# Turning the token rows of the next expert behind the down product instead of ahead of it

### Which function is being tuned?

```python
def hierarchical_moe(h, w_rg, b_rg, w_re, b_re, w_gate, w_up, w_down):
...
    hid = jax.nn.silu(jnp.einsum('td,edf->tef', hf, w_gate)) * jnp.einsum('td,edf->tef', hf, w_up)
    y = jnp.einsum('tef,efd->td', hid * gate[..., None].astype(hid.dtype), w_down)
```

### Which lines change?

In the cycle of each engine one step changes its place. On TensorE `down(k - 1)` comes ahead of `turn_rows(k + 1)`; on VectorE `evac_rows(k + 1)` comes last, behind `hidden(k)` and `y_half(k - 1)`. That holds for the written-out part (turns 2 and 3) and for the loop (turns 4 to 15), in both layers, since both run the same functions. Waits, buffers, transfers and all other engines stay as they are.

```diff
                 gate_up(0, 1, base + 2)
+                down(0, 0, base + 4)
                 turn_rows(0, 2)
-                down(0, 0, base + 4)
                 gate_up(0, 2, base + 5)
+                down(0, 1, base + 7)
                 turn_rows(0, 3)
-                down(0, 1, base + 7)
                 with pe.Fori(0, 6) as i:
                     for k in range(2):
                         b = base + 8 + 3 * k
                         gate_up(i, 3 + k, b)
+                        down(i, 2 + k, b + 2)
                         turn_rows(i, 4 + k)
-                        down(i, 2 + k, b + 2)
...
                 for k in (1, 2):
-                    evac_rows(0, k + 1)
                     hidden(0, k)
                     y_half(0, k - 1)
+                    evac_rows(0, k + 1)
                 with e.Fori(0, 6) as i:
                     for k in range(2):
-                        evac_rows(i, 4 + k)
                         hidden(i, 3 + k)
                         y_half(i, 2 + k)
+                        evac_rows(i, 4 + k)
```

### What does the profiler show before the change?

One profiled execution on the slowest core, in us unless ns is written; L12 is line 12 of the kernel. 1 busy time (PEld: TensorE's weight loads), 2 busy tenths in 40 slices (PEclk: granted clock), 3 DMA queues, 4 the chain that ended last, 5 costly groups with the idle time before them and its releaser, 6 DMA issues. The chain is left out here.

```text
span 1529.0 us, 22559 instructions
## 1 busy us (share of the span) xinstructions
PE 1249.9 (82%) x8931; PEld 1098.3 (72%) x8931; DVE 603.7 (39%) x1165; ACT 439.4 (29%) x1018; POOL 162.5 (11%) x129
## 2 busy tenths in 40 slices
PE   1899999987899963999951998857998982899990
PEld 1799999986899953888831998844334972788870
DVE  2312223339522241121116359869666333121215
ACT  4423244452212130000006443326544240000002
POOL 0300000005000002000011025553000002000002
PEclk9899999998999956999975999976998975899995
DMA  8572232220232205899982147663244102699975
GB/s 240 208 283 82 87 101 89 82 84 20 86 105 87 80 1 214 323 368 369 364 283 87 58 158 237 211 227 113 111 173 158 56 28 112 239 362 371 362 271 197
DMA packets 113408, 270.88 MB, mean 177 GB/s; under 512 B 11094, under 2 KB 69742, under 8 KB 105134
## 3 DMA queue, kind: packets, MB, share of 16 engines
q1 hardware_dynamic: 92768, 230.77, 42.6%
q0 software_dynamic: 9424, 33.13, 5.8%
q10 hardware_dynamic: 11142, 5.96, 1.4%
HBM read 225.43 MB, written 44.40 MB: 176 GB/s over the span
## 5 line engine op out<-in xcount | busy, mean ns | idle before, releaser
L999 PE MATMUL ps<-hT_parts,wh 128*128 128x260 f32 x1280 | 367.0, 287 | 0.0
L1145 PEld LDWEIGHTS ps<-U,ring 128*128 128x128 f32 x2048 | 237.3, 195 | 20.4 <-issue 20.4
L999 PEld LDWEIGHTS ps<-hT_parts,wh 128*128 128x128 f32 x1280 | 246.6, 193 | 0.0
L1145 PE MATMUL ps<-U,ring 128*128 128x128 f32 x2048 | 238.0, 278 | 5.9 <-DVE U L1604 5.9
L997 PE MATMUL ps<-x_parts,wh 128*128 128x260 f32 x768 | 220.0, 286 | 8.2 <-ACTq L764 7.3
L998 PE MATMUL ps<-x_parts,ring_parts 128*128 128x260 f32 x768 | 217.6, 283 | 0.0
L1366 DVE TENSOR_TENSOR ring_parts<-ring,wh 128x1024 fp32r<-128x1024 f32 x80 | 97.9, 1224 | 248.5 <-ACT wh L725 248.5
L997 PE MATMUL ps<-V_parts,wh 128*128 128x260 f32 x512 | 147.9, 289 | 7.6 <-DVE U_parts L1482 4.6
L997 PEld LDWEIGHTS ps<-x_parts,wh 128*128 128x128 f32 x768 | 145.7, 190 | 8.7 <-ACTq L764 7.5
L998 PE MATMUL ps<-V_parts,ring_parts 128*128 128x260 f32 x512 | 146.6, 286 | 0.0
L998 PEld LDWEIGHTS ps<-x_parts,ring_parts 128*128 128x128 f32 x768 | 145.6, 190 | 0.0
(11 more groups left out here) (249 smaller groups left out, 1674.9 us busy)
## 6 DMA issues: line engine op xcount, KB each, us to landing
ring<-in_w_e_gate SPq DMA_DIRECT2D x32, 1024.0 KB, 6.6
ring<-in_w_e_up SPq DMA_DIRECT2D x32, 1024.0 KB, 9.2
ring<-in_w_e_down SPq DMA_DIRECT2D x32, 1024.0 KB, 9.6
ring<-in_w_uv SPq DMA_DIRECT2D x24, 1024.0 KB, 5.6
U<-slots_dram SPq DMA_DIRECT2D x32, 512.0 KB, 7.1
slots_dram<-U SPq DMA_DIRECT2D x32, 512.0 KB, 10.1
ring<-in_cache_k SPq DMA_DIRECT2D x32, 512.0 KB, 4.4
ring<-in_cache_v SPq DMA_DIRECT2D x32, 512.0 KB, 5.1
```

The source lines that it names most:

```text
L999: ins = pe.matmul(to, wh[:, chunk % 2, c, :], rhs_l(c, half), start=False, stop=last and c == DC - 1)
L1145: ins = pe.matmul(ps[:, 2 + q, f * SLOTS:(f + 1) * SLOTS], w[:, c, (f % 2) * P:(f % 2 + 1) * P], xsT[:, q, c, :], start=c == 0, stop=c == ...
```

### How fast was the old version?

| | us |
|---|---|
| median of 3 runs | 1531.9 (1530.91 to 1532.7) |
| the profiled execution | 1530.91 |
| its span | 1529.0 |
| TensorE busy | 1249.9 (82%) |
| VectorE busy | 603.7 (39%) |
| ScalarE busy | 439.4 (29%) |
| GpSimd busy | 162.5 (11%) |
| mean granted TensorE clock | 0.896 |

### What did the forecast say?

The prediction took TensorE to bound the kernel, with transfers just keeping up. Pauses of 28 x 1.77 = 49.6 us, less 2 us at the first phase's tail, gave 47.6 us more: 1579.5 us, range 1569.5 to 1592.

### Faster or slower?

Change in run time: +2.8%.

The changed kernel takes 1573.57 us (median of 3 runs, 1571.46 to 1576.24) against 1531.9 us (1530.91 to 1532.7): ratio 1.0279, 95% interval 1.0262 to 1.0295, 41.7 us more. The profiled execution has a span of 1573.3 us against 1529.0, 44.3 us more. The forecast was 47.6 us more, 1579.5 us in a range of 1569.5 to 1592.

What follows compares the result with a forecast made beforehand.

Steps and rivals of the forecast that it cites:

- TensorE sets the pace, the transfers only keep up: Expert phases: TensorE has no hole in its 11.45 us cycle; DMA share falls towards 0.87, no new wait for transfers.
- Rival 3: Expert phases: TensorE has room, or the transfers carry the pace, so no difference, 1532 us; chance 0.03.
- The pause at each of 28 turns: Turns 2 to 15 in both expert phases lose the down product as cover: 28 x 1.77 = 49.6 us.
- Its size: Each pause ahead of gate and up costs 1.77 us: 1.69 from turn to product start, 0.08 in the product.
- The copy isn't late behind the half output: VectorE in the expert cycle: the half output is hidden by the turn with 0.2 us to spare, nothing added.
- Rival 2: VectorE is late: half output wholly ahead of the copy in series, 28 x 0.69 = 19 us more, 1599 us; chance 0.04.
- The tail of the first phase: Last store to gather: a little less queued ahead of that store, 2 us gained, bounds 0 and about 10 us.
- No fall of the clock: TensorE's granted clock in the expert phases stays at 1.00 behind pauses of 1.52 us, costing nothing.
- rival 1: TensorE's clock falls in the 28 pauses, 1.7 us each: 48 us more, 1627 us; chance 0.04.
- The sum: Whole kernel: 49.6 - 2 = 47.6 us more, 1579.5 us.

Runs made afterwards that it cites:

- The swap of the waits: The changed kernel, with TensorE in gate and up waiting for the gating product's signal first and the copy's signal last; 1572.54 us.
- TensorE's order alone: The kernel before with only TensorE's half of the diff, VectorE's code staying as before; 1577.05 us.

### Why was the prediction right, point by point?

- **TensorE sets the pace, the transfers only keep up.** Right. With 1.6 us more in a cycle the DMA share fell to 0.87 to 0.88 and no wait for a transfer appeared in the phases. Rival 3 falls: the weight loads' share of 16.17 in 20 us would have left 2.2 us of a cycle free, enough for the pause, but the cycle grew by the whole 1.62 us.
- **The pause at each of 28 turns.** The place and the count were right, and the turn inside the down product shows the cause: with 1.72 us of cover nothing is lost, with 0.86 us 0.81 a cycle, with none 1.62.
- **Its size.** This is the term that was mis-sized. It was taken from the earlier trace rows, from turns outside the loop: 1.77 us. The 4 such pauses did cost that (13.21 and 13.23 us for a cycle). The 24 inside the loop cost 13.07 - 11.45 = 1.62 us. 4 x 1.77 + 24 x 1.62 = 46.0 us where 49.6 was forecast; the two phases measure 22.89 + 22.86 = 45.75. The swap of the waits shows part of the difference. By the same error the idle time ahead of gate and up came as 44.4 us and not as about 48.
- **The copy isn't late behind the half output.** Right: it starts 1.08 us after the turn, and TensorE's order alone, where nothing stands ahead of the copy, is not faster. Rival 2 falls.
- **The tail of the first phase.** 2 us forecast, 1.95 in the trace; that it fits so well is luck. The 2 us were chosen between bounds of 0 and 10, not worked out, and the reason given, that less stands in the queue when the last store comes, is not what the trace shows. SyncE issued that store 3.1 us sooner against the half output (1.1 us behind its start instead of 4.2), but from there to the gather it took 10.7 us instead of 9.6. The upper bound of 10 us was what the queue held: taking the transfers out of the gather's way gains 9.9 us.
- **No fall of the clock.** Right for this pause: 1.00 in both phases. The rule cited from the Trainium skill ("TensorE: Matmul & The Clock Gate", "A second HAM failure mode: psum-queue depth-cycling"), that short idles between groups of matmuls going round the PSUM banks can make the clock swing between its levels, does not agree with the changed kernel, where none of 30 pauses of 1.3 to 1.5 us did so. The run with the copy made twice agrees with it at 9 of its 30 pauses of 2.45 to 2.65 us. The chance of 0.04 for rival 1 rested on two instances of the pause; the changed kernel adds 28.
- **The sum.** 47.6 us forecast, 44.3 in the span and 41.7 between the medians. Of the 3.3 us between forecast and span, 3.8 are the size of the pauses, and the rest of the kernel takes 0.5 back. The 2.6 us between span and medians lie within the spread of the runs and are left unexplained.

### What carries over to other kernels?

Where a producer's turn on the busiest engine has to be copied by another engine before its next use, what counts is how much independent work stands between the turn and that use, against the copy plus its signal; here 1.72 us of it was enough, and each 0.86 us less cost 0.81 us a cycle. A sample of the very pause, found elsewhere in the trace of before, prices it well, but look whether it stands in the loop or outside it. And issue the last stores of a stage ahead of the next stage's loads, and hold those back while they would collide: loads that nobody needed yet stood in the way of a gather that everything waited for.

### What did the runs show of the hardware that was not expected?

- The order of two waits ahead of a product matters when the last to be fulfilled is not the last to be written: 1.51 us against 1.41 outside the loop, 1.39 against 1.32 for every second one inside.
- The length of a pause does not by itself tell whether it costs TensorE's clock. Pauses of 2.45 to 2.65 us cost it in 9 of 30 cases in the expert phases, nearly every third in order, 1.6 us each; pauses of 2.39 to 2.53 us in 4 of 5 cases in the key and value stage; pauses of 1.3 to 1.5 us in none of 30. What else decides was not tried.
- Ten gathers landed in 5.8 us each in the kernel before, and in 10.4 us with 4 MB of loads issued around them, and the load of `w_k` among these took 24.5 us to land (11.5 in the kernel before).
